# Layer norm statistics: one sum on VectorE and two matmul pairs in place of eight, in a hybrid decoder step

### Which function is being tuned?

```python
def layer_norm(x, g, b):
    xf = x.astype(jnp.float32)
    mu = jnp.mean(xf, -1, keepdims=True)
    var = jnp.mean(jnp.square(xf - mu), -1, keepdims=True)
    return ((xf - mu) * lax.rsqrt(var + EPS) * g + b).astype(x.dtype)

def decoder_layer(x, pos, lp, past):
    x = layer_norm(ALPHA * x + 0.5 * swiglu(x, lp['ffn_wg'][0], lp['ffn_wu'][0], lp['ffn_wd'][0]), lp['ln_g'][0], lp['ln_b'][0])
    y, st = token_mixing(x, pos, lp, past)
    x = layer_norm(ALPHA * x + y, lp['ln_g'][1], lp['ln_b'][1])
    x = layer_norm(ALPHA * x + 0.5 * swiglu(x, lp['ffn_wg'][1], lp['ffn_wu'][1], lp['ffn_wd'][1]), lp['ln_g'][2], lp['ln_b'][2])
    return x, st
```

### What was edited?

VectorE keeps two running sums in a residual stage: the sum of chunks 0 to 6 (in `mean_sb`) and the sum of their squares (in `rstd[:, 1, :]`), two additions for each chunk from 1 to 6. TensorE takes the statistics twice in a stage instead of eight times: once of the two sums, after chunk 7, and once of chunk 7 itself. A new semaphore `sq_added` tells TensorE that the sums are ready and ScalarE that a buffer of squares is free.

```diff
             def residual(n, y_chunk):
-                def stats(g):
-                    pe.wait_ge(sq_done, n * KC + g + 1)
-                    mm(banks[6][:, 0:TOK], mean_w, z[:, g, :], start=(g == 0), stop=(g == KC - 1), skip_group_check=True)
-                    mm(banks[7][:, 0:TOK], mean_w, ln_squares[:, g % 2, :], start=(g == 0), stop=(g == KC - 1),
-                       skip_group_check=True).then_inc(stat_done, 1)
...
-                    if g:
-                        stats(g - 1)
-                stats(KC - 1)
+                stats(n, False)
+                stats(n, True)

+            def stats(n, last):
+                if last:
+                    pe.wait_ge(sq_done, (n + 1) * KC)
+                    summed, squared = z[:, KC - 1, :], ln_squares[:, (KC - 1) % 2, :]
+                else:
+                    pe.wait_ge(sq_added, (n + 1) * (KC - 2))
+                    summed, squared = mean_sb[:, :], rstd[:, 1, :]
+                part(banks[6][:, 0:TOK], mean_w, summed, start=not last, stop=last)
+                done = part(banks[7][:, 0:TOK], mean_w, squared, start=not last, stop=last)
+                if last:
+                    done.then_inc(stat_done, 1)
...
# ScalarE, square_chunks
-                    if n * KC + g >= 2:
-                        act.wait_ge(stat_done, n * KC + g - 1)
+                    if g >= 2:
+                        act.wait_ge(sq_added, n * (KC - 2) + max(g - 2, 1))
...
# VectorE
+            def add_up(n, c):
+                dve.wait_ge(z_done, n * KC + c + 1)
+                dve.wait_ge(sq_done, n * KC + c + 1)
+                if c > 1:
+                    dve.wait_ge(sq_added, n * (KC - 2) + c - 1)
+                total, squared = mean_sb[:, :], rstd[:, 1, :]
+                settle()
+                mark(tt(total, z[:, 0, :] if c == 1 else total, z[:, c, :], ALU.add))
+                tt(squared, ln_squares[:, 0, :] if c == 1 else squared, ln_squares[:, c % 2, :], ALU.add).then_inc(sq_added, 1)

             def residual(n, factor, ahead):
                 for g in range(KC):
                     ahead(g)
+                    if g >= 2:
+                        add_up(n, g - 1)
                     dve.wait_ge(y_full, n * KC + g + 1)
...
-                dve.wait_ge(stat_done, (n + 1) * KC)
+                dve.wait_ge(stat_done, n + 1)
```

More of the change, by code:

```diff
@@ L323, in build @@
             sem("high_done"), sem("low_done"), sem("low_x_ready"), sem("high_x_ready"))
-        x_restored = sem("x_restored")
+        x_restored, sq_added = sem("x_restored"), sem("sq_added")
         hidden_high_done, hidden_ready = sem("hidden_high_done"), sem("hidden_ready")
```

### What does the profiler show before the change?

One profiled execution on the slowest core, in us unless ns is written; L12 is line 12 of the kernel. 1 busy time (PEld: TensorE's weight loads), 2 busy tenths in 40 slices (PEclk: granted clock), 3 DMA queues, 4 the chain that ended last, 5 costly groups with the idle time before them and its releaser, 6 DMA issues.

```text
span 1457.5 us, 24721 instructions
## 1 busy us (share of the span) xinstructions
PE 1302.7 (89%) x9806; PEld 1146.9 (79%) x9806; DVE 806.6 (55%) x1531; ACT 523.8 (36%) x768; POOL 94.5 (6%) x160
## 2 busy tenths in 40 slices
PE   6999997997777989999799999799877787999994
PEld 5999996564455789999799999775545566999993
DVE  5555547765565265554565553678464644555433
ACT  3433435222343153433354333433133434343331
POOL 9000001001000010000200000100100001000001
PEclk9999998998889989999989999899987898999997
DMA  7654573756072225545635555576522522554540
GB/s 255 207 191 144 159 227 128 243 180 211 10 215 67 79 98 190 192 139 160 213 120 174 173 159 178 187 229 203 178 94 89 144 77 96 174 173 155 160 120 30
DMA packets 254823, 226.70 MB, mean 156 GB/s; under 512 B 12628, under 2 KB 234946, under 8 KB 254594
## 3 DMA queue, kind: packets, MB, share of 16 engines
q1 hardware_dynamic: 250530, 220.79, 47.6%
q0 software_dynamic: 4192, 4.53, 0.9%
HBM read 221.42 MB, written 3.86 MB: 155 GB/s over the span
## 4 chain that ended last, share of the span: by engine, by line
PE 80%; DVE 11%; issue 3%; SPq 2%; ACT 2%; DMA 1%; POOL 0%; DVEq 0%; ACTq 0%
PE bank L717 21%; PE bank L718 20%; PE bank L719 20%; PE bank L639 7%; PE bank L880 3%; PE bank L942 1%; PE bank L726 1%; PE bank L727 1%; SPq L405 1%; DVE bc_pages L1846 1%; PE bank L992 1%; DVE bc_pages L1863 1%; DVE rstd L1746 1%; SPq L414 1%; DVE w_low L1447 1%
## 5 line engine op out<-in xcount | busy, mean ns | idle before, releaser
L717 PE MATMUL bank<-x_high,w_low 128*128 128x264 f32 x1408 | 408.0, 290 | 26.7 <-DVE x_low L1429 22.6
L718 PE MATMUL bank<-x_low,w_high 128*128 128x264 f32 x1408 | 404.7, 287 | 0.0
L719 PE MATMUL bank<-x_high,w_high 128*128 128x264 f32 x1408 | 404.2, 287 | 0.0
L1447 DVE TENSOR_TENSOR w_low<-weights,w_high 128x2048 fp32r<-128x2048 f32 (+1 forms) x172 | 347.8, 2039 | 69.7 <-ACT w_high L1161 53.8
L717 PEld LDWEIGHTS bank<-x_high,w_low 128*128 128x128 f32 x1408 | 270.4, 192 | 30.9 <-issue 27.9
L718 PEld LDWEIGHTS bank<-x_low,w_high 128*128 128x128 f32 x1408 | 271.5, 193 | 0.0
L719 PEld LDWEIGHTS bank<-x_high,w_high 128*128 128x128 f32 x1408 | 269.9, 192 | 0.0
L717 PE MATMUL bank<-hidden_high,w_low 128*128 128x264 f32 x704 | 204.9, 291 | 0.0
L719 PE MATMUL bank<-hidden_high,w_high 128*128 128x264 f32 x704 | 200.0, 284 | 0.0
L718 PE MATMUL bank<-hidden_low,w_high 128*128 128x264 f32 x704 | 199.6, 284 | 0.0
L1203 ACT ACTIVATE w_high<-weights 128x2048 fp32r<-128x2048 f32 (+1 forms) x88 | 163.8, 1861 | 6.3 <-DMA weights<-in_ffn_wu_dram 6.1
(11 more groups left out here) (311 smaller groups left out, 1694.5 us busy)
## 6 DMA issues: line engine op xcount, KB each, us to landing
weights<-in_ffn_wg_dram SPq DMA_DIRECT2D x44, 1024.0 KB, 5.2
weights<-in_ffn_wu_dram SPq DMA_DIRECT2D x44, 1024.0 KB, 7.5
weights<-in_ffn_wd_dram SPq DMA_DIRECT2D x64, 704.0 KB, 5.9
weights<-in_w_in_dram SPq DMA_DIRECT2D x20, 1024.0 KB, 5.9
bc_pages<-in_cache_bc_kv_dram SPq DMA_DIRECT2D x128, 128.0 KB, 2.3
ring<-in_cache_bs_kv_dram SPq DMA_DIRECT2D x96, 128.0 KB, 2.1
ring<-in_cache_bw_kv_dram SPq DMA_DIRECT2D x12, 512.0 KB, 4.0
weights<-in_cache_bs_kv_dram SPq DMA_DIRECT2D x32, 128.0 KB, 2.4
```

Source lines behind the costliest of these rows:

```text
L717: mm(out, w_low, v_high, start=start, stop=False)
L718: mm(out, w_high, v_low, start=False, stop=False)
L719: return mm(out, w_high, v_high, start=False, stop=stop)
L1447: tt(low(k, half), raw(k, half), high(k, half).bitcast(F32), ALU.subtract).then_inc(low_done, 1)
```

### How long did it take before?

| | us |
|---|---|
| median of 3 runs | 1460.16 |
| lowest and highest run | 1459.80, 1461.14 |
| the profiled execution, its time | 1459.3 |
| its span from the first to the last instruction | 1457.5 |
| TensorE matmul busy in it | 1302.7 (89%) |
| VectorE busy | 806.6 (55%) |
| ScalarE busy | 523.8 (36%) |

### What was predicted before the run?

The prediction took TensorE's own work to bound the residual stages. Down stages 21.6 plus stages behind the mixing 10.0 less late last chunks 0.3 gave 31.3 us, hence 1428.5 us, range 1423.5 to 1436.

### Faster or slower?

The kernel now needs 2.3% less time.

The changed kernel took 1425.86 us (median of 4 runs, 1421.81 to 1431.33), the kernel before 1459.98 us (4 runs, 1457.95 to 1461.14). The ratio is 0.9774, with a 95% interval of 0.9758 to 0.9789: faster by 34 us. The forecast was 1428.5 in a range of 1423.5 to 1436.0. The profiled execution of the changed kernel took 1421.81 us with a span of 1420.0, the shortest of its four.

A forecast was written before the change was run, and what follows sets the result against it.

The forecast's parts named there:

- What TensorE gives up: Down stages: six of eight statistics sets leave TensorE's path at 0.90 us each, 5.40 us a stage, 21.6 for four.
- The stage behind the mixing: Two such stages gain 5.0 us each, 10.0 together, after TensorE's wait for `z[1]` before chunk 3.
- VectorE's pairs: VectorE's added additions: 0.90 us a pair, hidden beside TensorE except at three down stages' last chunks, 0.3 us in all.
- The loads: Down-slot loads keep up with 8.02 us chunks; the mixing's first weights land in 7.3 us, hidden with 1.5 to spare.
- The norms and the clock behind them: Norms stay as long; clock rises shifting 2 us give or take 1 us behind each of five norms, 5 in all.
- two readings: Behind norms, the clock's rise moves with the work, 31 us flat, or does not, 31 us with a spread.
- Its own signs of being wrong: Steps staying above 8.1 us, additions over 1.3 us, or time between stages changing by more than 1 us each.
- (a): Clock or its phase: five late rises behind norms, 1433.5 us, up to 1437 with dearer additions; 14% on the late side.
- (b): Mixing loads do not come earlier and swallow 5.3 us from each of two down stages: 1439 us; 6% including mixtures.
- (c): Loads bound the shorter chunks, so down stages gain nothing and 10 us are left: 1450 us; 3%.
- (e): Statistics had filled a gap that stays, so TensorE's freed time brings no change: 1460 us; 2%.
- (d): VectorE's pairs of additions bound the stage; at 3.5 us per addition the kernel slows to 1507 us; 3%.

The follow-up runs named there:

- e2: Changed kernel plus six sets of statistics matmuls per stage with unused results, after chunks 1 to 6: 1459.51 us, ratio 1.000 to the kernel before.
- e3: Changed kernel with two more VectorE additions, results unused, behind the first of each pair: 1429.74 us, ratio 0.9792 to the kernel before.
- e1: The changed kernel run again, unedited: 1426.46 us, ratio 0.9785 to the kernel before.
- e12: The changed kernel run a third time, unedited: 1427.16 us, ratio 0.9776 to the kernel before.
- e5: Changed kernel plus one set of statistics matmuls with unused results, after chunk 3 of each stage: 1438.04 us, ratio 0.9850 to the kernel before.
- e9: Changed kernel with 16 constant matmuls in each norm and 8 before each mixing's wait for the fourth sample's cache: 1427.22 us, ratio 0.9771.
- e4: Changed kernel with 16 matmuls of constants, results unused, behind each norm's statistics: 1425.83 us, ratio 0.9767 to the kernel before.
- e7: Kernel before the change with 16 matmuls of constants, results unused, behind each norm's statistics: 1458.12 us, ratio 0.9986.

### Why was the prediction right?

**What TensorE gives up.** 0.90 us for a set, six sets in a stage: 5.40 us for a down stage. Stage n = 2 measures 63.67 before and 58.23 after, 5.44 less. Right, and e2 shows that it is the whole cause of what the stages gain.

**The stage behind the mixing.** 5.0 us forecast with the wait for `z[1]` taken off; measured 32.77 - 27.86 = 4.9. The wait is 0.62 us.

**VectorE's pairs.** 0.90 us forecast, 0.77 measured, hidden as the step said (e2, e3). The last chunk of three stages was forecast 0.1 us late. By the cheaper pair it is on time in n = 2 (8.01 us).

**The loads.** Here one term was mis-sized. The first weights of the mixing were to be hidden "with 1.5 us to spare". In three profiles of the changed kernel ScalarE waits for them, 0.48 us in e1, and the last chunk of n = 0 and n = 3 comes up to 0.4 us late. The 7.3 us of the earlier trace rows are the median of the two halves of that load, which took 6.2 and 8.3 us, and ScalarE had to wait for the later one. In the changed kernel the halves take 5.0 to 5.5 and 7.9 to 8.6 us, and SyncE issues them up to 0.9 us behind the release instead of 0.1 (e1, n = 3: issued at 892.47, where `z[5]`, which waits for the same signal, starts at 891.61). It costs 0.2 to 0.8 us in all.

**The sum.** 31.3 us forecast for the stages, and 31.3 us in the first profile (30.6 to 30.7 in e1 and e12). That the first agrees to the tenth is in part luck, since it waited for the load at n = 0 alone.

**The norms and the clock behind them.** "As long as before", from the copy of the mean to the first matmul, was right: 7.5 us at every norm. What changed is behind it. The clock rises about 4 instead of 9 us after TensorE resumes, at four norms of five in the first profile, and this shortens each of the three feed-forward pieces by 1.4 us. The prediction had put a shift of the rise at 2 us, worth 1 us each, either way, and outside its sum. The shift was 5 us, and a quarter of it was won, not half. Of its two readings, the rise does not follow the work: with one idle set in each stage (e5) it came 8.7 instead of 3.6 us behind the first matmul at norm 2. The Trainium skill, in "TensorE: Matmul & The Clock Gate", Part 1, says that the monitor is not started by the kernel and that the same kernel can behave differently from run to run. These profiles agree as far as they go: the same kernel had the rise at norm 0 after 9.6 us in one profile and after 3.3 us in e1.

**Its own signs of being wrong.** Two of the three that it named came. Steps stayed above 8.1 us at the last chunk of n = 0 and 3 (8.2 to 8.4), and the time between the stages changed by more than 1 us (1.4 to 1.5 in each feed-forward piece, 1.0 to 2.5 in the mixings). The additions stayed below 1.3 us. So the account of the stages held, and the assumption that nothing outside them moves did not.

**The rivals.** (a), the clock, is real, but came the other way: 4.4 us won behind the norms. In the mixings the three profiles lie between 1.0 us won and 3.6 us lost, and how much of that is the clock is not shown. (b) did not come in its size: it would lose 10.6 us, and in the three profiles the mixings grew by at most 3.6. A part of it may be in there, since TensorE's wait for the fourth sample's cache grew from 3.6 to between 3.9 and 4.6 us. (c) and (e) fall by the steps of 8.02 us. (d) falls by the pair's 0.77 us and by e3.

**From 31.3 to 34 or 33 us.** For the profiles of e1 and e12 the sum is 30.7 and 30.6 of stages, 4.4 behind the norms, a loss of 2.5 and 3.6 in the mixings, and at the two ends 0.2 won and 1.0 lost: spans of 1424.7 and 1427.0 against 1457.5, 32.8 and 30.5 less. So the forecast of 31.3 came out at 33 by the medians because two things that it left out nearly cancel, and that is luck: in the first profile they did not, and it was 37.5. What sets the place and the length of a low stretch in a mixing for one run stays open; e9 did not settle it.

### What carries over to other kernels?

Where one engine is busy throughout a stage, take a removed instruction's price from starts, by comparing a step that has it with one that lacks it, and subtract the waits that its time had covered: here that gave 31.3 us, and three profiles have 30.6 to 31.3. Sums along a free dimension that feed a matmul over partitions can go to an engine that waits anyway, and the matmul is needed once. Where a table gives one median time to landing for the two halves of a load, take the later half for what waits for both. Cut profiles into pieces and compare piece by piece before explaining a difference of a few microseconds: here the stages without a late load repeat to 0.1 us, as do the feed-forward pieces at one time of the clock's rise, while the whole spreads by 10.

### What did the runs show of the hardware?

- Behind the same norm, TensorE's clock rose 3 to 5 or 8.7 to 9.6 us after the first matmul in all unfilled profiles. The late rise costs 1.3 to 1.5 us of the feed-forward piece (148.0 to 148.3 against 146.7 us).
- Behind a wait of 4.4 us in the mixing the clock stayed at 1.2 GHz for 17 us, though TensorE was busy for 15.96 of 16.90 us. It took 5 of the 6.1 us by which that mixing was longer than the same one elsewhere (260.9 against 254.8 us). Single runs of one kernel therefore say little about a change of 5 us: one idle set in each stage cost 5.2 us by the stages and 11.6 us by the medians of four and five runs.
- Keeping the clock at 2.4 GHz through the norms with idle matmuls (e4) brought nothing in the median (1425.83 against 1426.46 us), where the clock rose after 4 us without them: in the 10 us from 508 us on ScalarE was busy for 9.97 and TensorE for 8.53. Such matmuls did not hold the clock each time: it fell some 6 us behind the norm at norms 1 and 4 of e7 and at norm 2 of e9.
- Two additions of 128x264 in fp32 without a wait between them start 0.34 us apart, though each shows 0.43 us.
